# A fixed buffer for 2 MB of a late pair's expert weights, and the final norm's vector, both loaded in the front

### What does this kernel compute?

```python
xn = rmsnorm(x, norm_mix_g)
proj = xn @ w_in                                  # 1024 x 2048
z = concat(conv_mixer(proj[:, :1536]), pool_mixer(proj[:, 1536:]))
x = x + z @ w_out                                 # 1024 x 1024
xt = rmsnorm(x, norm_ffn_g)
gates, idx = softmax of the top 4 of 32 of xt @ router_w + router_b
for e in range(32):
    gu = xt @ w1[e] + b1[e]                       # w1[e] 1024 x 2048
    gate, lin = min(gu[:, :1024], 7), clip(gu[:, 1024:], -7, 7)
    out = (gate * sigmoid(1.702 * gate) * (lin + 1)) @ w2[e] + b2[e]
    acc += combine[:, e:e+1] * out                # w2[e] 1024 x 1024
y = rmsnorm(x + acc, final_norm_g)
# also returned: the last rows of the conv and pool states
```

### What does the change do?

A buffer `held` of 2 MB (128 partitions x 16 KB) is added. GpSimd's transfer scratch is cut to 256 bytes, and its stores of the state rows move to ScalarE's queue, right behind the copy that makes them. In the front, behind the step load (1, 1), SyncE loads the first 256 rows of w1 of the first expert of pair 14 into `held`, and then, behind a wait for `z_conv_made`, the final norm's vector. In the period of pair 14 that piece isn't loaded again, the other expert's piece of this unit is loaded in two halves, and the product takes its weights from `held`.

```diff
@@
+        held = sb("held", [P, 2, 2 * F])
...
+            def load_w1_rows(pair, kk, e, slot):
+                rows = exp_w1[0][bass.ds(pair * 2 + e, 1), kk * 2 * P:(kk + 1) * 2 * P, :]
+                for j in range(2):
+                    nc.sync.dma_start(ring_w1[:, slot, e, j:j + 1],
+                                      rows.rearrange("e (p j) n -> p (e j) n", j=2)[:, j:j + 1]).then_inc(landed[slot], 16)
...
+            def load_held():
+
+                rows = exp_w1[0][PAIRS * 2 - 4, 0:2 * P, :]
+                nc.sync.dma_start(held[:], rows.rearrange("(p j) n -> p j n", j=2)).then_inc(held_landed, 16)
...
-            def load_period(h, b, pair, last=False):
+            def load_period(h, b, pair, last=False, kept=False):
...
                 for i in range(4):
                     sp.wait_ge(used, 12 * h + first + i - 3)
+                    if kept and i == 0:
+                        load_w1_rows(pair, i, 1, first % UNITS)
+                        continue
...
-                load_period(h7, 0, PAIRS - 2)
+                load_period(h7, 0, PAIRS - 2, kept=True)
                 load_period(h7, 1, PAIRS - 1, last=True)
...
                 for j in range(2):
                     sp.wait_ge(w_mix_used, KD * (2 * i + j + 1))
                     load_step(i, j)
+            load_held()
+            sp.wait_ge(z_conv_made, 1)
+            nc.sync.dma_start(gain[:], final_norm_g[None, :].to_broadcast([P, D])).then_inc(g_final_landed, 16)
             sp.wait_ge(w_mix_used, IN_BLOCKS + KD)
             load_step(2, 1)
...
+                    if kept and j == 0 and c == 0:
+                        pe.wait_ge(held_landed, 2 * h + 2)
                     for e in range(2):
                         weights = ring_first[:, slot, j, e] if direct else ring_w1[:, slot, e, j]
+                        if kept and e == 0:
+                            weights = held[:, j]
...
-            nc.scalar.dma_start(gain[:], final_norm_g[None, :].to_broadcast([P, D])).then_inc(g_final_landed, 16)
...
                     last = A(cache_rows[at_row:at_row + n], psum[at_row:at_row + n, CACHE_BANK, :], ACT.Copy)
                 last.then_inc(cache_read, 1)
+                act.wait_ge(cache_read, 1)
+                nc.scalar.dma_start(new_conv_prompt[0, 0], cache_rows[0:CB]).then_inc(cache_stored, 16)
...
+                for b in range(NB):
+                    nc.scalar.dma_start(new_pool_sample[0, b, PB - NT:PB, :],
+                                        cache_rows[96 + b * NT:96 + (b + 1) * NT]).then_inc(cache_stored, 16)
...
-            pool.wait_ge(cache_read, 1)
-            nc.gpsimd.dma_start(new_conv_prompt[0, 0], cache_rows[0:CB]).then_inc(cache_stored, 16)
...
-    nc = bacc.Bacc("TRN2", target_bir_lowering=False, num_devices=1)
+    nc = bacc.Bacc("TRN2", target_bir_lowering=False, num_devices=1, dynamic_dma_scratch_size=256)
```

More of the change, by code:

```diff
@@ L278, in hybrid_moe_layer @@
         third_landed = sem("third_landed")
+        held_landed = sem("held_landed")
         bias_landed = sem("bias_landed")
@@ L862, in turn_caches, with first_product @@
                 last.then_inc(cache_ready, 1)
-            def first_product(h, b, i, j, first=False, late=False):
+            def first_product(h, b, i, j, first=False, late=False, kept=False):
                 at_unit = i if first else (4 if b else -2) + i
@@ L929, in spread_tile, with period @@
                 mm(psum[0:rows[t], 6 + j % 2, :], z, y_low[:, c, :], start=False, stop=True).then_inc(spread, 1)
-            def period(h, b, first=False, spreads=True, final=False):
+            def period(h, b, first=False, spreads=True, final=False, kept=False):
                 direct = first and isinstance(h, int)
@@ L960, in period @@
                             pe.wait_ge(gt_read, 2 * i + j + 1)
-                        first_product(h, b, i, j, first, late=(direct or second) and i + j == 0)
+                        first_product(h, b, i, j, first, late=(direct or second) and i + j == 0,
+                                      kept=kept and i == 0)
                         if spreads and 2 * i + j < 3:
@@ L1039, in round_of @@
                 h7 = reg(nc.tensor, r * HALF + HALF - 1, ROUNDS * HALF)
-                period(h7, 0)
+                period(h7, 0, kept=True)
                 period(h7, 1, final=True)
@@ L1205, in copy_caches @@
                 last.then_inc(cache_read, 1)
+                act.wait_ge(cache_read, 1)
+                nc.scalar.dma_start(new_conv_prompt[0, 0], cache_rows[0:CB]).then_inc(cache_stored, 16)
+                nc.scalar.dma_start(new_conv_sample[0].rearrange("b j c -> (b j) c"),
+                                    cache_rows[32:32 + NB * CB]).then_inc(cache_stored, 16)
+                nc.scalar.dma_start(new_pool_prompt[0, 0], cache_rows[64:64 + PB]).then_inc(cache_stored, 16)
+                for b in range(NB):
+                    nc.scalar.dma_start(new_pool_sample[0, b, PB - NT:PB, :],
+                                        cache_rows[96 + b * NT:96 + (b + 1) * NT]).then_inc(cache_stored, 16)
             def sigmoids(h, b):
```

### What did one profiled run look like?

The page is one execution under the profiler, slowest core; times in us unless marked ns, Lnnn a source line. Parts: engine busy times, 40 slices in busy tenths (PEclk is TensorE's granted clock), DMA queues, the critical chain, the costliest instruction groups (busy, mean ns, idle before and its releaser), DMA issues.

```text
span 1038.8 us, 11529 instructions
## 1 busy us (share of the span) xinstructions
PE 956.9 (92%) x4621; PEld 407.7 (39%) x4621; DVE 299.4 (29%) x523; ACT 178.0 (17%) x375; POOL 80.8 (8%) x75
## 2 busy tenths in 40 slices
PE   8999999999998989989898998989898998988886
PEld 8999433333332323333232333333232333333232
DVE  5898422131311222221221222221121222221024
ACT  5355321101010201001020201001020201001012
POOL 5984002000000000000000000000000000000001
PEclk9999999999999999999999999999999999999999
DMA  9966899999999999999999999999999999999992
GB/s 317 326 278 260 358 425 424 429 427 427 428 428 428 429 427 430 428 430 427 428 429 428 429 428 429 428 430 428 429 428 428 430 428 429 427 426 430 425 416 107
DMA packets 39694, 420.35 MB, mean 405 GB/s; under 512 B 5306, under 2 KB 5854, under 8 KB 13031
## 3 DMA queue, kind: packets, MB, share of 16 engines
q1 hardware_dynamic: 38799, 418.18, 95.7%
q10 hardware_dynamic: 512, 1.63, 0.5%
q0 software_dynamic: 352, 0.13, 0.0%
HBM read 418.62 MB, written 1.49 MB: 404 GB/s over the span
## 4 chain that ended last, share of the span: by engine, by line
PE 49%; DMA 48%; issue 1%; SPq 1%; ACT 0%; POOL 0%; DVE 0%; ACTq 0%; POOLq 0%; DVEq 0%
DMA ring<-in_exp_w 47%; PE psum L880 19%; PE psum L906 15%; PE psum L684 2%; PE psum L686 2%; PE psum L685 2%; PE psum L781 1%; PE psum L718 1%; PE psum L717 1%; PE psum L716 1%; PE psum L829 1%; PE psum L783 1%; PE psum L928 1%; DMA x_acc<-in_x_sample 1%; PE psum L784 1%
## 5 line engine op out<-in xcount | busy, mean ns | idle before, releaser
L880 PE MATMUL psum<-ring,work 128*64 128x512 f32 x2048 | 470.9, 609 | 57.2 <-DMA ring<-in_exp_w 56.7
L880 PEld LDWEIGHTS psum<-ring,work 128*64 128x64 f32 x2048 | 141.3, 139 | 340.6 <-issue 262.3
L906 PE MATMUL psum<-ring,work 128*64 128x512 f32 x1024 | 227.0, 595 | 8.5 <-DMA ring<-in_exp_w 7.8
L906 PEld LDWEIGHTS psum<-ring,work 128*64 128x64 f32 x1024 | 73.2, 137 | 142.8 <-issue 141.8
L1210 ACT ACTIVATE work<-work 128x512 f32<-128x512 f32 x32 | 19.7, 631 | 541.3 <-DVE work L1546 541.3
L1534 DVE TENSOR_TENSOR x_acc<-x_acc,psum 128x512 f32<-128x512 f32 (+1 forms) x90 | 57.5, 678 | 180.7 <-PE psum L929 180.7
L1546 DVE TENSOR_SCALAR work<-psum 128x512 f32<-128x512 f32 x32 | 20.6, 686 | 260.7 <-PE psum L880 260.7
L1564 DVE SCALAR_TENSOR_TENSOR y_low<-psum,gate_of,y_high 128x512 fp32r<-128x512 f32 x32 | 24.0, 751 | 200.2 <-ACT y_high L1218 199.4
L1723 POOL TENSOR_TENSOR x_norm<-x_acc,gain 128x512 f32<-128x512 f32 x2 | 2.6, 1276 | 850.4 <-DVE x_acc L1609 850.4
L1165 ACT ACTIVATE work<-psum,vecs 128x128 f32<-128x128 f32 x128 | 35.3, 382 | 108.6 <-PE psum L829 102.1
L1218 ACT ACTIVATE y_high<-psum,gate_of 128x512 fp32r<-128x512 f32 x32 | 22.0, 688 | 103.9 <-PE psum L906 102.1
(11 more groups left out here) (255 smaller groups left out, 743.9 us busy)
## 6 DMA issues: line engine op xcount, KB each, us to landing
ring<-in_exp_w SPq DMA_DIRECT2D x182, 2048.0 KB, 26.9
ring<-in_exp_w SPq DMA_DIRECT2D x18, 1024.0 KB, 22.9
ring<-in_w_in SPq DMA_DIRECT2D x3, 2048.0 KB, 20.3
ring<-in_w_out SPq DMA_DIRECT2D x1, 4096.0 KB, 12.7
ring<-in_exp_w SPq DMA_DIRECT2D x4, 512.0 KB, 23.9
ring<-in_w_in SPq DMA_DIRECT2D x3, 512.0 KB, 9.3
bias_rows<-in_exp_b SPq DMA_DIRECT2D x12, 64.0 KB, 2.2
out<-x_norm SPq DMA_DIRECT2D x3, 256.0 KB
```

The costliest lines, as they stand in the source:

```text
L880: last = mm(psum[e * SLOTS:(e + 1) * SLOTS, c, :], gathered_t[:, 2 * i + j, e, :], weights[:, c * BANK:(c + 1) * BANK], start=False, stop= ...
L906: last = mm(psum[e * SLOTS:(e + 1) * SLOTS, y_bank + c, :], h_t[:, 4 * i + j, e, :], ring_w2[:, slot, e, j, c * BANK:(c + 1) * BANK], star ...
```

### How fast was the old version?

| what | value |
|---|---|
| time, median of 3 | 1041.81 us |
| the profiled execution's own time (first to last instruction, its span) | 1038.8 us |
| TensorE busy | 956.9 us (92%) |
| granted TensorE clock | 9 tenths or more in every fortieth of the span |
| bytes moved | 420.35 MB, mean 405 GB/s |
| first product (L880): busy, idle before it | 470.9 us, 57.2 us, of which 56.7 us waiting for weights |
| second product (L906): busy, idle before it | 227.0 us, 8.5 us, of which 7.8 us waiting for weights |
| chain that ended last | TensorE 49%, DMA 48% |
| loads of 2 MB from the experts' weights | 182, 26.9 us from issue to landing |
| the same in the first 180 us | 20, 11.5 us from issue to landing |
| issue of one step load by SyncE (L549) | 0.37 us; from 37.8 us (first) to 101.3 us (last) |

### Faster or slower?

New time over old: 0.9955, so close to no change.

The changed kernel takes 1035.99 us (median of 4 runs, 1033.45 to 1037.81) against 1041.74 us of the kernel before (4 runs, one more than in the table above, 1040.52 to 1042.92): 5.75 us less, a ratio of 0.9955 with a 95% interval of 0.9938 to 0.9972. It is faster, and the time lies within 0.3 us of the 1036.2 us predicted.

The account below looks back on a forecast made before the run. The prediction took the expert-weight stream to bound the kernel from about 115 us on; 4.9 and 1.2 us gained, less half a microsecond, gave 1041.8 - 5.6 = 1036.2 us, range 1034.3 to 1039.6.

Parts of the forecast that it names:

- Can TensorE use it: Between pair 14's first unit, near 890 us, and 979 us TensorE idles some 12 us, more than the 4.9 us wanted.
- the held piece's term: 2.10 MB of pair 14 leave the full stream for the idle front, 4.9 us at 427 GB/s.
- The vector's term: The final norm's vector, 0.52 MB, moves to the front; its 1.2 us come out of the full stream too.
- the landing time of 4.5 us: The vector's load at its old place lands in 4.5 us, amid weights, so its 1.2 us were counted as gain.
- the premise that the stream binds from about 115 us on: From about 115 us on the stream of expert weights was taken to bound the kernel.
- The deduction of half a microsecond: Half a microsecond taken off the gain for state-row stores on ScalarE's queue before pair 1's sigmoids and contention in the front.
- the way to a slower kernel: Eleven stores, 4.1 us, before pair 1's sigmoids and step loads pushed back: over 6.1 us, ending near 1044 us; slower 0.06.

### Why the forecast time was right, and which of its terms was not

**Main cause.** The kernel is bound by one stream of expert weights at 427 GB/s, and 2.10 MB of it, one expert's half unit of pair 14, were loaded ahead into a buffer of their own, in a hole of the front in which the DMA engines stood idle 8.4 of 15 us. With the piece held and the final norm's vector left where it was, the kernel took 1035.5 us against 1040.1 us before (ratio 0.9950, 0.9932 to 0.9967). With the same piece held, but loaded inside the full stream, it took 1039.5 us, a ratio of 0.9991 (0.9979 to 1.0004), 4.0 us more, and no run of the one kernel overlaps one of the other. Both have the rest of the change, the stores on ScalarE's queue among it; they differ in where the 2.10 MB were loaded and in the place of the vector's load, which moved alone brought nothing (below).

**Can TensorE use it: right.** The forecast counted 12 us of idle time between the pair that uses the held piece and the last wait for weights, enough for 4.9 us. The waits of that stretch add up to 12.3 us before and to 6.7 us after. In the changed kernel TensorE waits for no weight between 860 and 932 us and is 5.5 us ahead at 934 us; the last wait ends at 973.54 us, not 979.15, and the tail moves along.

**The size of the held piece's term: right.** It was put at 4.9 us. The time from the start of the last unit of pair 13 to that of pair 15 was 118.78 and 117.43 us in the two profiled kernels without the held piece and 113.27, 114.09, 113.46 and 112.89 us in the four with it: on average 118.1 and 113.4, a difference of 4.7 us. One and the same stretch varies by about 1.3 us between executions, so the 5.6 us seen between the first two traces is the term and a share of that spread.

**The vector's term: wrong.** The forecast added 1.2 us for 0.52 MB "amid weights". Moved alone, the vector left the time unchanged (1040.9 against 1040.1 us, ratio 1.0000, 0.9988 to 1.0011), and with or without it the changed kernel's trace is at the same place at 860 us (860.27 and 860.04 us). In the runs alone a gain of 1.2 us lies just at the edge of the interval; the traces speak against it, as TensorE's first wait for a weight ends at 292.62, 293.27 and 292.90 us in three profiled kernels with the vector moved, and at 292.70 and 292.41 us in the two with it at its old place (the kernel with the held piece inside the stream is left aside, as its stream runs late by design). Two steps failed. One was to take the landing time of 4.5 us as a sign of the full stream, the other the premise that the stream binds from about 115 us on. The vector was issued at 110.0 us, right behind 2 us in which the engines were idle; the ring was just beginning, and until about 265 us TensorE, not the stream, set the pace of the chain. Without the vector the ring's first loads landed in 8.8 us and not 9.8, and from 146 to 158 us, with less queued, the engines moved 4.79 MB where they had moved 5.04. These 0.25 MB are half of the vector's 0.52 MB; where the rest went stays open. That nothing is left at the first wait is what the traces show.

**The deduction of half a microsecond: not called for.** Neither the front nor the stores cost anything. TensorE was full from 60 to 110 us before and after. ScalarE issued eleven stores in 3.9 us and still had to wait for VectorE before the sigmoids. With that, the way to a slower kernel that the forecast named, eleven stores ahead of the sigmoids and step loads pushed back in the front, fell as well. So the sum of 5.6 us was 4.9 + 1.2 - 0.5, of which the last two terms both stood for nothing that was measured and together made it 0.7 us too much. That the forecast of 1036.2 us lies 0.2 us from the measured 1035.99 us is therefore luck in part: the two errors partly cancel, and the measured 5.75 us has an interval of 2.9 to 6.5 us (0.9972 and 0.9938 of 1041.74), which can't tell 4.9 from 5.6.

**The trace and the medians.** The two profiled executions differ by 2.7 us only, the medians by 5.75. In the profiled execution of the changed kernel TensorE's clock was at 1.2 GHz from about 985 to 991 us, behind an idle gap of 2.66 us, and 32 products took 16.68 us that took 13.91 us in the one of before. These 2.8 us lie on the path. Of the six profiled kernels three have this drop and three don't, with and without the held piece in either group; runs of the kernel before alone spread over 5.8 us (1038.2 to 1044.0). By these it is an affair of the execution, not of the change; what decides it wasn't found.

### What carries over to other kernels?

In this kernel, bound by one stream, a byte was worth its transfer time only where it left a stretch in which the engines are full for one in which they are idle, and where the engine that consumes it still had idle time between the byte's use and its last wait. Look up the busy share at both places and the consumer's waits in between; a long landing time alone proves neither. A piece taken away ahead of a stretch in which the ring's loads wait for the consumer was given back there. A piece added behind that stretch, where the engines were full again (2.10 MB at 162 us), cost its whole 5 us, although TensorE waited for a weight because of it only from 258 us on.

### What did the runs show of the hardware?

- The clock behind a short idle gap is not the same from one execution to the next. Behind the gap of 2.6 to 3.1 us ahead of the last pair's second products it fell to 1.2 GHz in three of six profiled kernels (32 products in 16.5 to 16.7 us) and stayed at 2.4 GHz in the other three (13.9 us). The page "TensorE: Matmul & The Clock Gate" of the Trainium skill says in Part 1 that the clock has these two levels and that the moment of a change varies from run to run, as the hardware's own watch runs free of the kernel; these traces agree on the two levels and show the clock falling in some executions and not in others, with up to 2.8 us on the path at this one place.
- It fell all along the stream as well, behind the same wait. In the kernel before TensorE stood idle for 2.7 us ahead of one unit of every pair, twelve times from 332 to 979 us; behind seven of them 16 products took 8.4 to 8.8 us, behind five 7.09 us. In the changed kernel it was eight of eleven. Inside the stream that costs no time, as the next waits for weights are shorter by as much (behind the wait at 332 us the clock fell in the changed kernel and not before, and the product at 361 us began at 361.07 and 361.15 us); at the last unit, with no wait for a weight behind it, 1.6 us lie on the path.
- A gap that the profile calls "issue" can be the engine's own program. Products without any dependence came out only 2.62 us after the last one before them, behind a wait that the profile doesn't name as the releaser, the reading of a value and a branch on it, and each of the six profiled kernels has this gap. Which of them takes the time wasn't tried.
- The stream is not perfectly even. Twelve units (eleven and a half with the held piece) took 0 to 1.5 us more than at 9.79 us each, in traces whose DMA share reads full throughout. Where that comes from stays open.
